# Array-packed rounds, a blank start and one moved product in an eight-core transformer step

### What does this kernel compute?

```python
s = jnp.einsum('bthd,btjhd->bthj', q.astype(jnp.float32), kg) * (Dh ** -0.5)   # cached keys
o = jnp.einsum('bthj,btjhd->bthd', p, vg) / den                                # cached values
...
b = jnp.cumsum(gc, axis=2)                                                     # sums of gates
qe = qc * jnp.exp(b)
ke = kc * jnp.exp(-b)
A = jnp.where(tril, jnp.einsum('bhid,bhjd->bhij', qe, ke), 0.0)
o = jnp.einsum('bhij,bhjv->bhiv', A, vc) + jnp.einsum('bhid,bhdv->bhiv', qe, S)
S = jnp.exp(bl)[:, :, 0, :, None] * S + jnp.einsum('bhjd,bhjv->bhdv', kc * jnp.exp(bl - b), vc)
```

### Which lines change?

- Cached values: two tiles of values are taken together; heads 4 and 5 of both tiles share a round (three rounds for two tiles, before four).
- Prefix state: head 3's 96 columns are cut in three pieces of 32, which stand beside the other heads (three groups of products for a tile, before four); five evictions in place of two bring the state together.
- Sums of later gates: three one-row products and four small ScalarE copies put them into row 0 of the gates, so each tile takes one product and not two.
- Products of chunks 1 and 2, and the outputs over three chunks, are issued alternately by chunk and not chunk after chunk.
- Ten products of zeros go ahead of everything; the fourth part of the cached keys goes after the next tile (rc0).

```diff
+            pe.wait_ge(ready, 3)
+            for _ in range(WARM_UP):
+                pe.matmul(psum[:, 7, :], blank[:, 0:P], blank, start=True, stop=True)
...
-                for h in range(HA):
-                    r0, b = 32 * (h % 4), P * (h // 4)
...
+                for u in (t, t + 1):
+                    pe.wait_ge(c_in[u % 2], 16 * (HA // 2 + u // 2) + 16)
+                    for h in range(4):
+                        decode_value(u, h, h)
+                for quad in range(4):
+                    mm = decode_value(t + quad // 2, 4 + quad % 2, quad)
+                mm.then_inc(c_used, 2)
...
-            by_tokens(pe, "v1", 3, TILES, ALL, None, {0: lambda: decode_keys(2), 3: lambda: decode_keys(3)})
+            by_tokens(pe, "v1", 3, TILES, ALL, None, {0: lambda: decode_keys(2)})
             by_tokens(pe, "rc0", 3, OWN_T, (3,))
+            decode_keys(3)
...
+            def later_sums():
+                pe.wait_ge(ls_done, 3)
+                for t in range(3):
                     rows = PRE_ROWS[3] if t == 2 else P
                     rest = (later[:, 1], later[:, 0], gg[:, 3])[t]
-                    mm = pe.matmul(psum[0:n, bank, 0:CK], C("sixteenth", rows)[:, 0:n], rest[0:rows], start=False, stop=True)
+                    mm = pe.matmul(psum[32 * t:32 * t + 1, 4, 0:CK], C("sixteenth", rows)[:, 0:1], rest[0:rows], start=True, stop=True)
                 mm.then_inc(e_mm, 1)
...
+                pe.matmul(psum[0:n, bank, 0:CK], C("after", n)[:, 0:n], gg[0:n, t, :], start=True, stop=True).then_inc(e_mm, 1)
...
-                for h in range(HC):
-                    mm = pe.matmul(head(6, h)[0:DK], kc[0:n, t, DK * h:DK * h + DK], vc[0:n, t, DV * h:DV * h + DV],
-                                   start=t == 0 and h % 2 == 0, stop=t == 3, skip_group_check=True)
+                for h in range(HC - 1):
+                    for a, b, of in ((0, 64, h), (64, DK, h), (DK, P, HC - 1)):
+                        k0 = DK * h + a if of == h else DK * of + 32 * h
+                        mm = pe.matmul(head(6, h)[a:b], kc[0:n, t, k0:k0 + b - a], vc[0:n, t, DV * of:DV * of + DV],
+                                       start=t == 0 and h % 2 == 0, stop=t == 3, skip_group_check=True)
...
             o_chunks(0)
-            o_chunks(1)
             pe.wait_ge(g_done, 3)
             pe.wait_ge(a_done, 2)
             pe.wait_ge(z_ev, 5)
+            later_sums()
+            o_chunks(1)
+            pe.wait_ge(e_ev, 4)
             suffix_sums(0, 5)
...
-            pe.wait_ge(s0_ev, 2)
-            chunk_products(1, 4)
-            chunk_products(2, 6)
+            pe.wait_ge(s0_ev, 5)
+            for h in range(HC):
+                of_1 = chunk_product(1, 4, h)
+                of_2 = chunk_product(2, 6, h)
...
-            for c in range(3):
-                r = slice(CHUNK * c, min(CHUNK * c + CHUNK, MINE))
-                state = (S[0], S[1], s0)[c]
-                for h in range(HC):
+            for h in range(HC):
+                for c in range(3):
+                    r = slice(CHUNK * c, min(CHUNK * c + CHUNK, MINE))
+                    state = (S[0], S[1], s0)[c]
                     mm = pe.matmul(head(4, h)[r], qkT[0:DK, 0, h, r], state[0:DK, DV * h:DV * h + DV], start=False, stop=True, skip_group_check=True)
...
+            for t in range(3):
+                act.activation(gg[0:1, t, :], psum[32 * t:32 * t + 1, 4, 0:CK], ACT.Copy).then_inc(e_ev, 1)
+            act.activation(gg[0:1, 3, :], C("sixteenth", 1)[:, 0:1].to_broadcast([1, CK]), ACT.Copy, scale=0.0).then_inc(e_ev, 1)
...
+            act.activation(S[0][0:DK, 0:2 * DV], psum[0:DK, 6, 0:2 * DV], ACT.Copy).then_inc(s0_ev, 1)
+            act.activation(S[0][0:DK, 2 * DV:3 * DV], psum[0:DK, 7, 0:DV], ACT.Copy).then_inc(s0_ev, 1)
+            for i in range(3):
+                act.activation(S[0][32 * i:32 * i + 32, 3 * DV:4 * DV], psum[DK:P, 6 + i // 2, DV * (i % 2):DV * (i % 2) + DV], ACT.Copy).then_inc(s0_ev, 1)
```

More of the change, by code:

```diff
@@ L136, in core_table @@
     col("after")[:] = np.tril(np.ones((P, P)), -1) / GATE_NORM
+    col("after")[0, :] = 1.0
     col("sixteenth")[:] = 1 / GATE_NORM
@@ L173 @@
 SPLIT_AFTER = (9, 11, 13)
+WARM_UP = 10
 def raw_slot(i):
@@ L230, in build @@
         mix_whole = sb("mix", [P, KT, MINE])
+        with nc.sbuf_tensor("blank", [P, 512], F32R) as blank_all:
+            blank = blank_all[:, :]
         rc = sb("output_gates", [P, CV])
@@ L726, in gla_out @@
             return psum[0:MINE, 4 + h // 2, DV * (h % 2):DV * (h % 2) + DV]
-        dec_out = cring[0:DEC, 1, :]
-        QUAD_AT = [P * (j + min(j, HA - 4)) for j in range(4)]
+        dec_out = cring[0:DEC, 0:2, :].rearrange("p a b -> p (a b)")[:, 2 * DA - 8 * P:2 * DA]
         dec_turned = psum[:, 4, 2 * P:2 * P + HA * DEC].rearrange("p (h t) -> p h t", h=HA)
@@ L808, in _ @@
             for t in range(RT):
-                pool.wait_ge(c_used, 2 * HA + t - 1 if t >= 2 else (2 * HA - 4 + t) // NG * NG + NG)
+                pool.wait_ge(c_used, 2 * HA + t // 2 * 2 if t >= 2 else (2 * HA - 4 + t) // NG * NG + NG)
                 pool.dma_start(cring[:, t % 2, :], cache_v[t]).then_inc(c_in[t % 2], 16)
@@ L958, in decode_turn, with decode_value @@
                 pe.transpose(psum[0:DEC, 3, 0:DROWS], p_d[0:DROWS, PIECE:PIECE + DEC], ident[0:DROWS, 0:DROWS]).then_inc(d_t, 1)
+            def decode_value(t, h, quad):
+                v = cring[:, t % 2, :] if t < RT else vt[0:DEC, 4, :]
+                r0, b = 32 * quad, P * (h // 4)
+                return pe.matmul(psum[r0:r0 + DEC, 4, b:b + P], pTd[0:P if t < RT else DEC, t, DEC * h:DEC * h + DEC],
+                                 v[:, P * h:P * h + P], start=t == 0 and h < 4, stop=t == RT, skip_group_check=True)
             def decode_values(t):
@@ L964, in decode_values, with decode_values_new, values @@
                     pe.wait_ge(ga_T, 5)
-                if t < RT:
-                    pe.wait_ge(c_in[t % 2], 16 * (HA // 2 + t // 2) + 16)
-                v = cring[:, t % 2, :] if t < RT else vt[0:DEC, 4, :]
+                for u in (t, t + 1):
[5 more added lines that the diff above has]
+                mm.then_inc(c_used, 2)
+            def decode_values_new():
                 for h in range(HA):
-                    r0, b = 32 * (h % 4), P * (h // 4)
-                    mm = pe.matmul(psum[r0:r0 + DEC, 4, b:b + P], pTd[0:P if t < RT else DEC, t, DEC * h:DEC * h + DEC],
-                                   v[:, P * h:P * h + P], start=t == 0 and h < 4, stop=t == RT, skip_group_check=True)
-                mm.then_inc(c_used if t < RT else d_o, 1)
+                    mm = decode_value(RT, h, h % 4)
+                mm.then_inc(d_o, 1)
             def decode_out_turn():
                 pe.wait_ge(do_c, 4)
-                for h in range(HA):
-                    a = QUAD_AT[h % 4] + P * (h // 4)
-                    mm = pe.transpose(psum[:, 4, 2 * P + DEC * h:2 * P + DEC * h + DEC], dec_out[:, a:a + P], ident[0:DEC, 0:DEC])
+                for h in range(4):
+                    pe.transpose(psum[:, 4, 2 * P + DEC * h:2 * P + DEC * h + DEC], dec_out[:, 2 * P * h:2 * P * h + P], ident[0:DEC, 0:DEC])
+                for h in (4, 5):
+                    for quad in (h - 4, h - 2):
+                        a = 2 * P * quad + P
+                        mm = pe.matmul(psum[:, 4, 2 * P + DEC * h:2 * P + DEC * h + DEC], dec_out[:, a:a + P], ident[0:DEC, 0:DEC],
+                                       start=quad < 2, stop=quad >= 2, skip_group_check=True)
                 mm.then_inc(do_t, 1)
-            def values(*ts, more=None):
+            def values(t, more=None):
                 def run():
-                    for t in ts:
-                        decode_values(t)
+                    decode_values(t)
                     if more:
@@ L1083, in _, with suffix_sums @@
             by_tokens(pe, "vc0", 0, TILES, ALL, GLA_FREE(kc_ev, 3), {2: decode_turn, 4: gate_turn})
-            by_tokens(pe, "vc0", 1, TILES, ALL, None, {1: values(0, 1, more=u_turn), 3: values(2, 3)})
+            by_tokens(pe, "vc0", 1, TILES, ALL, None, {1: values(0, more=u_turn), 3: values(2)})
             gates(0)
             gates(1)
-            by_tokens(pe, "vc0", 2, TILES, ALL, None, {1: values(4, 5, more=pool_maps), 3: values(6, 7)})
+            by_tokens(pe, "vc0", 2, TILES, ALL, None, {1: values(4, more=pool_maps), 3: values(6)})
             gates(2)
             gates(3)
-            by_tokens(pe, "vc0", 3, TILES, ALL, None, {1: values(8, 9), 2: values(RT), 3: lambda: gates(4)})
+            by_tokens(pe, "vc0", 3, TILES, ALL, None, {1: values(8), 2: decode_values_new, 3: lambda: gates(4)})
             decode_out_turn()
[L1093 to L1099, removed]
+            def later_sums():
+                pe.wait_ge(ls_done, 3)
+                for t in range(3):
                     rows = PRE_ROWS[3] if t == 2 else P
                     rest = (later[:, 1], later[:, 0], gg[:, 3])[t]
```

(49 more changed lines are left out.)

### What does the profiler show before the change?

The page is one execution under the profiler, slowest core; times in us unless marked ns, Lnnn a source line. Parts: engine busy times, 40 slices in busy tenths (PEclk is TensorE's granted clock), DMA queues, the critical chain, the costliest instruction groups (busy, mean ns, idle before and its releaser), DMA issues.

```text
span 805.2 us, 10257 instructions; the slowest of 8 cores (799.7 to 805.2 us)
## 1 busy us (share of the span) xinstructions
PE 784.8 (97%) x4403; PEld 558.9 (69%) x4403; DVE 486.4 (60%) x391; ACT 424.8 (53%) x378; POOL 31.2 (4%) x49
## 2 busy tenths in 40 slices
PE   6899999998999999999999999999999999999995
PEld 6899989886888878875425566666666666666663
DVE  4772434424423434411256888888888888888886
ACT  5822233413425316222228667777777777767765
POOL 0020000011000010100201000000000000000001
PEclk9999999999999999999999999999999999999998
DMA  8864456357342446989999999999999999999993
GB/s 261 299 196 161 156 171 186 128 185 217 104 178 82 165 153 217 324 314 339 304 325 322 345 346 344 340 331 348 348 339 330 346 344 341 334 343 346 340 339 101
DMA packets 35377, 215.19 MB, mean 267 GB/s; under 512 B 5043, under 2 KB 5622, under 8 KB 16244
## 3 DMA queue, kind: packets, MB, share of 16 engines
q1 hardware_dynamic: 32964, 204.56, 75.1%
q0 software_dynamic: 2224, 9.70, 4.0%
q10 hardware_dynamic: 144, 0.27, 0.1%
HBM read 212.75 MB, written 1.78 MB: 266 GB/s over the span
## 4 chain that ended last, share of the span: by engine, by line
PE 84%; DMA 8%; ACT 3%; DVE 2%; SPq 1%; issue 1%; POOL 0%; DVEq 0%; ACTq 0%
PE psum L625 22%; PE psum L627 21%; PE psum L626 21%; PE psum L691 6%; DMA w_raw_low_place<-in_w_down 4%; PE psum L633 4%; DMA general<-in_cache_kT 2%; DMA general<-in_xT 2%; PE psum L640 2%; PE psum L661 2%; PE psum L1193 1%; DVE w_split_places L598 1%; ACT w_split_places L593 1%; PE psum L900 1%; PE psum L970 1%; SPq L586 1%
## 5 line engine op out<-in xcount | busy, mean ns | idle before, releaser
L598 DVE TENSOR_TENSOR w_lo_in<-w_raw,w_hi_in 128x1536 fp32r<-128x1536 f32 (+4 forms) x59 | 93.8, 1597 | 152.9 <-ACT w_hi_in L593 152.4
L593 ACT ACTIVATE w_hi_in<-w_raw 128x1536 fp32r<-128x1536 f32 (+4 forms) x59 | 78.7, 1342 | 131.9 <-PE psum L627 58.9
L625 PE MATMUL psum<-w_hi_in,inputs_split 128*128 128x384 f32 (+4 forms) x432 | 148.1, 343 | 0.1
L626 PE MATMUL psum<-w_hi_in,inputs_split 128*128 128x384 f32 (+4 forms) x432 | 144.9, 335 | 0.0
L627 PE MATMUL psum<-w_lo_in,inputs_split 128*128 128x384 f32 (+4 forms) x432 | 144.8, 336 | 0.0
L625 PEld LDWEIGHTS psum<-w_hi_in,inputs_split 128*128 128x128 f32 (+2 forms) x432 | 76.6, 177 | 18.7 <-issue 15.6
L625 PE MATMUL psum<-w_split_places,h_high_part 128*72 128x512 f32 x220 | 86.7, 394 | 0.1
L627 PE MATMUL psum<-w_split_places,h_high_part 128*72 128x512 f32 x220 | 86.7, 394 | 0.0
L626 PE MATMUL psum<-w_split_places,h_low_part 128*72 128x512 f32 x220 | 86.4, 393 | 0.0
L626 PEld LDWEIGHTS psum<-w_hi_in,inputs_split 128*128 128x128 f32 (+2 forms) x432 | 76.7, 177 | 2.9
L627 PEld LDWEIGHTS psum<-w_lo_in,inputs_split 128*128 128x128 f32 (+2 forms) x432 | 76.5, 177 | 3.0
(11 more groups left out here) (309 smaller groups left out, 1192.7 us busy)
## 6 DMA issues: line engine op xcount, KB each, us to landing
w_raw<-in_w SPq DMA_DIRECT2D x45, 768.0 KB, 6.9
general<-in_w_gate SPq DMA_DIRECT2D x12, 1024.0 KB, 20.7
general<-in_w_up SPq DMA_DIRECT2D x12, 1024.0 KB, 23.4
general<-in_w_down SPq DMA_DIRECT2D x9, 1024.0 KB, 26.7
w_raw<-in_w_down SPq DMA_DIRECT2D x7, 1024.0 KB, 26.9
w_raw_high_place<-in_w_gate SPq DMA_DIRECT2D x6, 1024.0 KB, 19.9
w_raw_low_place<-in_w_gate SPq DMA_DIRECT2D x6, 1024.0 KB, 17.4
w_raw_high_place<-in_w_down SPq DMA_DIRECT2D x6, 1024.0 KB, 27.8
```

The costliest lines, as they stand in the source:

```text
L593: act.activation(w_hi[split_slot(i)][:, x], raw[raw_slot(i)][:, x], ACT.Copy).then_inc(whi_done, 1)
L598: dve.tensor_tensor(w_lo[split_slot(i)][:, x], raw[raw_slot(i)][:, x], w_hi[split_slot(i)][:, x].bitcast(F32), ALU.subtract).then_inc(wlo_ ...
L625: pe.matmul(out, a_hi_, b_hi_, start=first, stop=False, skip_group_check=True)
L626: pe.matmul(out, a_lo_, b_hi_, start=False, stop=False, skip_group_check=True)
```

### How long did it take before?

| what | us |
|---|---|
| median of 3 runs (lowest, highest) | 808.74 (808.66, 810.2) |
| profiled execution: time | 807.23 |
| profiled execution: span of the slowest core (of all: 799.7 to 805.2) | 805.2 |
| TensorE busy | 784.8 (97%) |
| VectorE, ScalarE busy | 486.4, 424.8 |
| TensorE waits for the first weights, for cached keys | 6.1, 2.6 (the longest 2.2) |

### What did the forecast say?

TensorE's order was taken to bound the kernel up to 425 us, with DMA engines full too in the FFN. Savings of 4.9 and 4.8 us put TensorE 9.7 us earlier; 5.3 us was taken off, giving 803.4 us (799.5 to 807.8).

### What happened to the run time?

The edit cost 1.1% of the run time.

The changed kernel takes 817.48 us (median of five; the lowest 815.08). Against the kernel before, the ratio is 1.0109, with a 95% interval from 1.0068 to 1.0149: slower by about 9 us. Two of its five runs (827.15 and 827.93 us) show two cores at a granted clock near 0.96, and the other three took 815.08 to 817.48 us. The profiled execution took 817.48 us, with a span of 815.5 us on its slowest core, core 6.

A forecast was written before the change was run, and what follows sets the result against it.

The forecast's parts named there:

- The prefix state: From 358 to 400 us: three in place of four rounds over four tiles give about 1.4 us.
- The sums: From 358 to 400 us: seven products for the sums at 0.65 us become five rounds, saving 1.3 us.
- The clock: TensorE's clock drops where it waits behind delayed gate exponentials and transposed queries; each stop costs about 3.8 us.
- the way to end slower: Five state evictions and new copies delay gate exponentials and transposed queries, so TensorE waits: 811 us; chance of slower 0.06.
- The loads: DMA full in the FFN, 0.97 busy from 358 us: weights come earlier by 4.9 us and little more.
- The keys: Before 320 us: one rc0 tile ahead of the keys' fourth part covers its wait and clock dip, 3.7 us.
- The cached values: Before 320 us: three rounds in place of four for two tiles save 0.25 us, five times: 1.2 us.
- the 4.9 us: TensorE's saving before 320 us: 3.7 us at the keys and 1.2 us at the cached values.
- The outputs over three chunks: From 358 to 400 us: outputs fall from 2.76 us to four rounds of about 0.35, saving 1.3 us.
- the interleaved chunk products: From 358 to 400 us: issuing chunk products alternately gives about 0.8 us.
- the 9.7 us: How much earlier TensorE reaches the FFN: 4.9 us won before 320 us and 4.8 us from 358 to 400.
- The gains after 358 us: Sums, prefix state, outputs and chunk products from 358 to 400 us: 4.8 us for TensorE, mostly becoming waiting for weights.

### Why was the prediction wrong?

The prediction was 803.4 us, and 817.48 us were measured. The main cause is one term: the prefix state's three groups of products do not run as three rounds. Put into the kernel before by itself, this part made it slower by 6.15 us (814.44 against 808.29 us).

**The prefix state (predicted: 1.4 us gained; measured: 5.1 us lost).** The prediction took three groups of pieces, of 64, 32 and 32 columns, for three rounds in place of four products. The four tiles took 5.88 us before (1.47, 1.47 and 2.94) and took 10.99 after (2.75, 2.75 and 5.49). Besides the run of this part alone, the changed kernel with this part put back took 807.57 us, and the changed kernel with every 64 cut into 32 and 32 took 804.42 us, with 4.30 us for the four tiles. Products that lie in different columns of the array ran side by side when all of them were 32 wide, and the 64 did not overlap with the 32 beside it. The weight loads of core 6 say the same in the changed kernel: 64 wide at 367.35 us, the two 32 wide together at 367.81, the next 64 at 368.26, which is 0.46 us for each change of width, while a whole product of 96 columns takes 0.37. The Trainium skill, TensorEngine Tiling (Array Packing), section Key Properties, has the rule: "Changing tiling mode (not just tile) drains the TensorE"; under Available Configurations it lists 128×64 and 128×32 as different configurations. By that rule a group costs two turns, not one, and the trace agrees: 0.92 us for a group.

**The sums (predicted: 1.3 us; measured: 0.8).** The three one-row products were taken for one round of 0.65 us, and took 1.36. Two have 128 rows and the third 64, and its weights load 0.74 us after the first two, which looks like one turn for each shape again; no run tried it. The seven products before took 5.3 us, 0.75 each and not 0.65, and the seven after took 4.5.

**The clock (predicted only behind waits for evictions).** Behind the slow prefix state the granted clock fell to 1.2 GHz on five of eight cores (0.89 on average from 376 to 392 us on four of them, which is 3.5 us at the lower level, and 0.79 on core 6, which is 6.7 us). On core 6 it was 0.58 from 384 to 392 us, and a chunk took 3.61 and 1.82 us in place of 1.87 and 0.97: 2.6 us. The profile shows no wait ahead of this fall: TensorE counts as busy with products of 64 and 32 columns for 5.49 us. But the ends of products in it are modelled, so a standstill between two of them would not show, and why the clock fell stays open. In the three kernels with the pieces of 64 and 32 it fell on five, four and three cores. In the kernel before, and in the kernels with whole products or pieces of 32, it fell there on none. The prediction had named a wait with a fall of the clock behind it as the way to end slower, but at the state's evictions. It came at the cached values: on cores 0 and 6, the two that ended last, the clock was 0.83 from 280 to 290 us, 3.4 us at the lower level or 1.7 us of work.

**The loads (time lost is not made up, as predicted; time won late is not lost, against it).** The prediction said that the DMA engines are full from 358 us on, so that weights come earlier by what TensorE wins before that, and by little more. Time lost is indeed not made up. Between 376 and 410 us the loads of the eight cores ran at 311.5 GB/s on average before and 265 after, which is 1.6 MB less for each core, or 4.7 us at 340 GB/s; on core 6 it was 312 and 241, or 7.1 us. Core 6 was only 3.7 us late when the FFN began (447.46 us, against 443.81 on core 3 before), and 10.8 us late when the last chunk had been split (805.87 against 795.05). Its place for each new chunk became free later, and the missing bytes came out at the end. A smaller part is a lower rate from 500 to 780 us, 338.4 GB/s and not 340.6 on average of the eight cores, nearly 2 us by estimate; why is not known.

For time won the prediction was wrong. The 311.5 GB/s left room: in the kernel with pieces of 32 the loads ran at 337.6 in that stretch, 0.9 MB more for each core, or 2.6 us at 340 GB/s. Its latest core used the last cached value only 0.7 us earlier than the latest core before (306.8 against 307.5), but began the FFN 4.2 us earlier (439.63 against 443.81), and this kernel took 3.9 us less (804.42 against 808.29 us).

**The keys (predicted: 3.7 us; right only for some cores).** The prediction read the core that ended last. Four of eight cores had waited for keys for 1.5 to 2.6 us, and those waits are gone (1.0 us at most after). The other four had waited 0.5 us or less and had nothing to gain. The first cached value was taken at 277.1 us on the latest core before and at 275.4 after, and on average of the eight cores at 274.3 and 273.8.

**The cached values (predicted: 1.2 us; the rounds right, a wait overlooked).** Two tiles took 0.77 us and not 0.98, which is 0.21 us of the 0.25 forecast. But five cores waited for values, 0.2 to 2.4 us in all. On core 6 the two loads went out at 273.65 us, after both tiles had been used, and TensorE began with the first of the next tiles at 277.95; a load takes 3.7 us to land in the median, and the second tile could only be used at 279.57, after a wait of 1.2 us. Before, no core waited there. The last cached value was used at 308.2 us on the latest core, and at 307.5 before: of the 4.9 us that were to be won by then, the latest core had none. What this costs at the end stays open. With the values one tile at a time again, and the cut prefix state kept, the ratio to the kernel before was 1.0034 (1.0022 to 1.0045) and not 1.0109, and the clock no longer fell there. But on another chip, where weights arrived about 1% slower, the pairs alone gave 1.0009 (0.9989 to 1.0029), and the kernel with pieces of 32 had 0.9991 without the pairs, against 0.9962 with them on the first chip.

**What was right, and what was luck.** The outputs over three chunks fell from 2.76 to 1.42 us, with pieces of 32, 32 and 8 columns side by side, and the interleaved chunk products from 2.20 to 1.47. TensorE waited for none of the five evictions of the state in the kernel with pieces of 32, so the way to end slower that the prediction feared did not come. With the one wrong term mended the kernel took 804.42 us, 0.4% less than before and near the predicted 803.4, but in part by luck. Of the 9.7 us that TensorE was to win before the FFN, 4.2 arrived on the latest core. The 4.9 us before 320 us, on which the forecast of 5.3 us rested, were 0.7. The gains after 358 us, of which it counted only 0.4 us, carried the result: 4.4 us by their rows (1.6 for the state, 0.8 for the sums, 1.3 for the outputs, 0.7 for the chunk products). And with the prefix state whole and all else of the change kept, the kernel took 807.57 us, a ratio of 0.9996 (0.9963 to 1.003): the other parts by themselves showed no gain clear of noise.

**What stays open.** The cut prefix state alone gives 1.0075 (1.0059 to 1.0092) and the whole change 1.0109 (1.0068 to 1.0149). The intervals meet, and the lowest run of the whole change, 815.08 us, is 0.8% above the kernel before. So whether anything else costs time at the end was not settled. The pairs of cached values and the slightly lower rate of the loads in the FFN are candidates; with the cut prefix state alone that rate was 340.8 GB/s from 500 to 700 us, and with the whole change 338.5. The blank products were not tried alone. They cannot be the cause of the slowdown, as the kernel with pieces of 32 has them too. The traces show no gain from them: the clock from 36 to 96 us was 0.97 on four cores before and on six after, and 1.00 on the rest.

### What carries over to other kernels?

Before counting products that stand side by side in the array as one round, check that they are cut to one width. Here pieces of 32, and of 8 beside 32, ran together, and 64 beside 32 did not; two products of 32 beside two others beat one of 64. Different numbers of rows are suspect too, though no run tried them. Where transfers are full afterwards, look at what a slower stretch of TensorE does to the release of places and so to GB/s, because busy time shows nothing of it. Read a wait on every core before it goes into a sum: the core that ended last had one that half of the others lacked.

### What did the runs show of the hardware?

Twelve products of 192 columns, all loaded 32 wide, took 1.11 us, and nine, of which three were 64 wide, took 2.75. TensorE's granted clock fell to its lower level behind a run of narrow products, with no wait in the profile ahead of it: 5.49 us of pieces of 64 and 32, counted as fully busy, and then 3.61 us for a chunk of 1.87. This came on 12 of the 24 cores of the three kernels that have these pieces. The same work in whole products (2.94 us) or in pieces of 32 (2.08 us) left the clock at 1.00 on all eight cores.
